# Row pairs of tiles 1 to 3 placed further apart in the merged instruction order

### What is the reference?

```python
h = x + merged @ w_out
q = (xt @ w_q)                                   # per head: two halves of 128
v1, i1 = lax.top_k(s1, 16); v2, i2 = lax.top_k(s2, 16)
top_s, sel = lax.top_k(cand, 16)                 # of the 256 sums
idx = jnp.take_along_axis(cand_idx, sel, axis=-1)
g = jax.nn.softmax(top_s, axis=-1)
ub = jnp.take(u, ib, axis=0)
act = jax.nn.gelu(jnp.einsum('pd,ped->pe', xb, ub), approximate=False)
vb = jnp.take(v, ib, axis=0)
out = jnp.einsum('pe,ped->pd', gb * act, vb)
```

### Which lines change?

Slots 128 to 511 (tiles 1 to 3) get places 3.9 us apart where all had 2.9 us. The stretch of the third group of dense stages (projection, mixers and feed of tiles 3 to 5) goes from 1.05 to 1.1, that of the fourth (tiles 6 to 8 and samples) from 1.25 to 1.15. The instructions are the same; their order on each engine differs.

```diff
-SLOT_US = 2.90
+PITCH = ((0, 2.9), (128, 3.9), (512, 2.9))
...
-        stretches = (1.3, 1.05, 1.05, 1.25)
+        stretches = (1.3, 1.05, 1.1, 1.15)
...
+        def pitch(p):
+
+            return [us for first, us in PITCH if p >= first][-1]
+
         def at_slot(p):
-            return start + p * SLOT_US + sum(extra for first, extra in gaps if p >= first)
+            us = sum((min(p, until) - first) * us for (first, us), (until, _) in zip(PITCH, PITCH[1:] + ((1e9, 0.0),)) if p > first)
+            return start + us + sum(extra for first, extra in gaps if p >= first)
...
         def done_at(t):
-            return v_at(t, tokens(t) - 1) + 2.0 * SLOT_US
+            return v_at(t, tokens(t) - 1) + 2.0 * pitch(P * t)
...
-                    yield at(t + 1, 0, 3.2 + 2.6 * part) if part < 2 else v_at(t, lanes * LANE * (part - 1)) + 4.0 * SLOT_US
+                    yield at(t + 1, 0, 3.2 + 2.6 * part) if part < 2 else v_at(t, lanes * LANE * (part - 1)) + 4.0 * pitch(P * t)
...
-                    yield v_at(t, lanes * c) + (5.0 * SLOT_US if c == 0 else 0.0)
+                    yield v_at(t, lanes * c) + (5.0 * pitch(P * t) if c == 0 else 0.0)
```

### What does the profiler show before the change?

The page is one execution under the profiler, slowest core; times in us unless marked ns, Lnnn a source line. Parts: engine busy times, 40 slices in busy tenths (PEclk is TensorE's granted clock), DMA queues, the critical chain, the costliest instruction groups (busy, mean ns, idle before and its releaser), DMA issues.

```text
span 4134.5 us, 40085 instructions
## 1 busy us (share of the span) xinstructions
PE 3062.2 (74%) x14004; PEld 1685.2 (41%) x14004; DVE 2434.9 (59%) x6237; ACT 717.4 (17%) x1573; POOL 2361.4 (57%) x2188
## 2 busy tenths in 40 slices
PE   8988448789967669878985767698965666656667
PEld 7877337677723236546762312244510000000111
DVE  3332893376778836357667856465566666665540
ACT  5451220243323200124221210000100000000000
POOL 0000341255667846456666766666677777777775
PEclk9999569899978789989996777698987777777999
DMA  4537878789999999899999999999999999999999
GB/s 151 170 127 275 259 236 304 250 326 414 414 344 378 352 374 410 327 348 397 413 412 349 369 354 401 386 408 412 412 397 409 409 409 406 409 407 373 409 409 351
DMA packets 458657, 1463.50 MB, mean 354 GB/s; under 512 B 52568, under 2 KB 139672, under 8 KB 438088
## 3 DMA queue, kind: packets, MB, share of 16 engines
q0 software_dynamic: 313344, 1140.99, 71.1%
q1 hardware_dynamic: 145112, 319.95, 21.3%
HBM read 1390.83 MB, written 71.11 MB: 354 GB/s over the span
## 4 chain that ended last, share of the span: by engine, by line
PE 33%; DMA 27%; POOL 21%; issue 8%; DVE 7%; ACT 2%; SPq 2%; POOLq 0%; DVEq 0%; ACTq 0%
DMA e_v_rows<-in_v,e_expT 18%; POOL e_v_rows L1849 11%; POOL e_u_rows L1839 10%; PE e_o_ps L2137 7%; PE O L1746 6%; PE X L1711 5%; DVE e_u_rows L2053 3%; PE X L1728 1%; PE X L848 1%; DMA jb_w<-in_w_big 1%; PE X L850 1%; PE X L849 1%; PE e_o_ps L848 1%; DMA n_st<-in_state 1%; PE e_o_ps L850 1%
## 5 line engine op out<-in xcount | busy, mean ns | idle before, releaser
L1839 POOL DMA_INDIRECT e_u_rows<-in_u,e_expert x1024 | 1122.1, 1096 | 1139.1 <-DVE e_dots L2053 477.0
L2137 PE MATMUL e_o_ps<-e_v_rows,e_zw 128*32 128x512 f32 x4352 | 1241.5, 766 | 580.3 <-DMA e_v_rows<-in_v,e_expT 567.0
L2053 DVE CUSTOM_DVE_ANT_0 e_u_rows<-e_u_rows,e_xn 128x1024 f32<-128x1024 f32 x1088 | 1325.8, 1219 | 548.9 <-DMA e_u_rows<-in_u,e_expert 427.7
L1849 POOL DMA_INDIRECT e_v_rows<-in_v,e_expT x1088 | 1174.2, 1079 | 597.2 <-PE e_o_ps L2137 317.1
L2137 PEld LDWEIGHTS e_o_ps<-e_v_rows,e_zw 128*32 128x32 f32 x4352 | 210.1, 124 | 1484.0 <-DMA e_v_rows<-in_v,e_expT 1142.4
L1746 PE MATMUL O<-f_oaT,f_ring 128*128 128x384 f32 (+2 forms) x1024 | 265.4, 414 | 2.4 <-issue 1.5
L802 DVE TENSOR_TENSOR jb_wl<-jb_w,jb_wh 128x512 fp32r<-128x512 f32 (+1 forms) x200 | 131.8, 687 | 183.7 <-ACT jb_wh L725 183.5
L1746 PEld LDWEIGHTS O<-f_oaT,f_ring 128*128 128x128 f32 x1024 | 176.6, 196 | 78.6 <-issue 12.2
L1711 PE MATMUL X<-f_oaT,f_ring 128*128 128x384 f32 (+2 forms) x512 | 135.9, 420 | 26.8 <-DMA f_ring<-in_w_feed 19.9
L725 ACT ACTIVATE jb_wh<-jb_w 128x512 fp32r<-128x512 f32 (+1 forms) x200 | 120.6, 628 | 160.6 <-PE X L850 66.4
L1711 PE MATMUL X<-f_obT,f_ring 128*128 128x384 f32 (+2 forms) x512 | 133.0, 414 | 17.9 <-DMA f_obT<-ob_cols 17.9
(11 more groups left out here) (312 smaller groups left out, 4539.9 us busy)
## 6 DMA issues: line engine op xcount, KB each, us to landing
f_ring<-in_w_feed SPq DMA_DIRECT2D x80, 1024.0 KB
jb_w<-in_w_big SPq DMA_DIRECT2D x48, 1024.0 KB, 8.7
ja_w<-in_w_big SPq DMA_DIRECT2D x24, 1024.0 KB, 5.1
e_v_rows<-in_v,e_expT POOLq DMA_INDIRECT x1088, 9.5
e_u_rows<-in_u,e_expert POOLq DMA_INDIRECT x1024, 9.6
z_feat<-jb_stage SPq DMA_DIRECT2D x64, 192.0 KB
e_sc<-scores SPq DMA_DIRECT2D x36, 256.0 KB, 6.5
z_feat<-ja_stage SPq DMA_DIRECT2D x32, 192.0 KB
```

The lines of the kernel that those rows point to most:

```text
L1839: pool.indirect_dma_start(u_ring[:, count % U_RING, :], None, u_dram, bass.IndirectOffsetOnAxis(ap=index, axis=0)).then_inc(u_got[count % ...
L1849: pool.indirect_dma_start(v_ring[:, count % V_RING, :], None, v_dram, bass.IndirectOffsetOnAxis(ap=expT[:, t % 2, n:n + 1], axis=0)).then_ ...
L2053: dve.tensor_tensor_reduce(u_ring[:, count % U_RING, :], u_ring[:, count % U_RING, :], xn[:, t % 2, :], 1.0, 0.0, ALU.mult, ALU.add, dots[ ...
L2137: last = pe.matmul(o_ps[32 * j:32 * (j + 1), cols], zw[:, part % 2, j, hot_col:hot_col + 32], v_ring[:, (first + j) % V_RING, cols], start ...
```

### How long did it take before?

| | before |
|---|---|
| median of 3 runs | 4153.2 us (4152.72 to 4165.62) |
| profiled execution | 4136.31 us, span 4134.5 us |
| mean granted TensorE clock | 0.841 of full speed |
| TensorE / VectorE / GpSimd busy | 74% / 59% / 57% of the span |
| moved by DMA | 1463.50 MB, mean 354 GB/s |
| gathers of rows (software queue) | 1140.99 MB, 71.1% of 16 engines' span |
| `e_u_rows` gathers | 1024, 1096 ns each on GpSimd |
| `e_v_rows` gathers | 1088, 1079 ns each on GpSimd |

### What was predicted before the run?

DMA was taken as full nearly throughout from 1800 us, TensorE and VectorE close behind. 356 us added in the tail less 287 given back, about 69, shaded to 50 for the gap: 4203 us, range 4120 to 4270.

### What happened to the run time?

The kernel now needs 1.6% more time.

| | before | after |
|---|---|---|
| median | 4153.97 us (4152.72 to 4165.62, 4 runs) | 4220.6 us (4217.19 to 4230.14, 4 runs) |
| ratio | | 1.0158, 95% interval 1.0133 to 1.0183 |
| span of the profiled execution | 4134.5 us | 4215.4 us |
| mean granted TensorE clock | 0.841 | 0.836 |
| moved by DMA | 1463.50 MB, mean 354 GB/s | 1463.50 MB, mean 347 GB/s |

The change made the kernel 67 us slower (1.6%). The two profiled executions differ by 81 us. Single executions of one kernel lie up to 25 us beside its median (the kernel before ran from 4129.26 to 4175.42 us beside the last two experiments), and its profiled execution, 4136.31 us, was some 18 us under its median. So the traces show where the time went, and the medians how much it was.

The account below looks back on a forecast made before the run.

Parts of the forecast that it names:

- some 137 fewer pairs: Last feed ends at slot 738 before and 601 after, so some 137 pairs leave the mixed stages and go behind them.
- 2.6 us for each of them: Row pairs alone: 77 pairs pass in 200 us, 2.6 us each; 137 pairs add 356 us at the end.
- 287 us: Mixed stages of tiles 3 to 8: they give back 287 us of the 356, estimated stage by stage.
- another 19 us: Ahead of tile 3's pairs: the gap of 31 us vanishes, so about 69 us slower is shaded to 50.
- The mechanism: Mixed stages: TensorE (167 of 200 us busy in a projection) and VectorE (170 in the mixer) leave DMA partly idle.
- The parts of the 287 us: Us given back: second projection 45, mixers 3 to 5 40, their feed 12, third projection 58, mixers 6-7 42, samples 50, last feed 40.
- the shares of 50 and 49 us: Second projection (tiles 3 to 5) and last feed: 45 of 50 us and 40 of 49 us given back.
- The seven shares: Full amounts in us, in order from second projection to last feed: 50, 50, 25, 75, 57, 57, 49.
- the forecast's sum before the gap: Whole kernel: 356 us added in the tail less 287 us given back, about 69 us slower.
- the way to a faster kernel: Mixer stretch, DMA share 0.97: stalls for rows could go, DMA stays full, end about 4110 us; chance of faster 0.25.

Follow-up runs that it names:

- the last two experiments: From the kernel before: slots 128 to 351 3.04 us apart and 352 to 735 2.7, 4110.6 us; then only the gap closed (128 to 351 at 3.04), 4125.57 us.

### Why was the prediction right?

The main cause, outright: the wide places take 136 of 615 row pairs (a pair is a gather of one `u` and one `v` row for each of 128 tokens, 1 MB) out of the mixed stages (those between 811 us and the end of the last feed, in which dense work and row pairs run side by side). There they had kept the DMA engines nearly full beside the dense work. The change puts them behind the last feed, where row pairs run alone and each costs 2.65 us, 361 us in all; the program gets back only 280 us ahead of them, because without the pairs the DMA engines run partly dry: their rate over the mixed stages falls from 381 to 360 GB/s at the same total of 1463.50 MB. That is 81 us between the two profiled executions and 67 us between the medians (4153.97 to 4220.6 us). With the wide pitch alone, and the stretches as before, the kernel was 69 us slower, so the pitch carries the change. In the opposite direction, with places closer than before in the late stages and a gap in the places closed, it was 44 us faster; the gap closed alone gave 29 us, and the intervals of these two kernels overlap.

Point by point:

- The forecast said that the dense stages would end with some 137 fewer pairs done, counted from the drawn places. It was 136. In the six other kernels too the count of slots ahead of the last feed's end in the plan gave the number of moved pairs in the trace to within 3.
- It said 2.6 us for each of them in the rows-alone stretch, 356 us. Measured: 2.65 us, 361 us.
- It said that the mixed stages would give back 287 us, since TensorE and VectorE are close behind DMA in them, and the closing of a gap of 31 us in the drawn places ahead of tile 3's pairs another 19 us: 306 us together, 50 us slower. Measured: 280 us together, the gap's gain contained in it, and 81 us between the traces. This is the term that was mis-sized, by 26 us. The mechanism held: TensorE's busy time in the projection of tiles 3 to 5 fell by 15 us and the stage by 16.
- The parts of the 287 us were further off than their sum and made up for each other, which is luck. The projection of tiles 3 to 5 gave back 16 us and not 45, the last feed 18 and not 40; the mixers of tiles 3 to 5 gave back 58 and not 40, mixers 6 and 7 67 and not 42. The first two were counted with too many pairs: the shares of 50 and 49 us stand for some 19 pairs each at 2.6 us, and 14 and 12 left. (The seven shares also add up to 363 us and not to 356.) The projection of tiles 6 to 8 (58 forecast, 59 measured) shows the mechanism best: DMA went from 402 to 371 GB/s, TensorE's wait for `v` rows from 39.6 to 4.6 us, and GpSimd's wait for VectorE to free `u` buffers from 54.8 to 102.5 us.
- The 19 us for the gap fit what was measured: with that gap alone closed the kernel was 29 us faster (ratio 0.9936, 0.9909 to 0.9964, which is 15 to 38 us). If the gap is worth the same beside the wide pitch, the thinning itself costs about 67 + 29 = 96 us, an estimate. Two kernels that kept the gap point the same way: thinned in mixers and samples alone, or in projections and feeds alone, they lost 31 and 78 us for 60 and 94 moved pairs, 0.71 us each, which is 96 us for 136. So it is chance that the forecast's sum before the gap, 69 us, is so near the 67 us measured with the gap closed.
- It named as the way to a faster kernel that thinner rows would take away waits of TensorE for rows and leave DMA full. Half of that came: the waits for rows did go. But DMA did not stay full without them; those waits were what a full DMA looks like from TensorE, and not what held it back.
- The predicted 4203 us lies 18 us under the measured 4220.6 us.

The stretches, the other half of the change, are no help: alone they made the kernel 42 us slower, with a gap of 65 us drawn into the feed of tiles 3 to 5, where the DMA share fell to 0.40 and 0.49 for 60 us. They add nothing to the pitch (69 us slower with the pitch alone, 67 with both). Part of the reason is that the wide pitch leaves no gap to be drawn; the gap's feed holds 18 of the 61 us of idle DMA time that the stretches alone added, and the cause of the rest is open.

What stays open: whether a pair's 2.65 us behind the last feed is set by the DMA engines or by GpSimd's issue. Both are nearly full there (DMA share 1.01 at 400 GB/s; GpSimd busy 1107 of 1478 us, and 303 us more between gathers with nothing to wait for). No run told them apart; the price of a moved pair is the same either way. Also open is whether pairs moved ahead of the last feed save time by themselves, beyond the closed gap. And whether a pair is dearer to take from a projection or feed than from a mixer: thinning only the former cost 78 us for 94 pairs, only the latter 31 us for 60, which the intervals don't separate safely.

### What carries over to other kernels?

Where a long memory-bound tail follows mixed stages, work for the tail is cheapest in the stages before it, as long as the memory system has room: count how many pieces stand ahead of the last dense stage in the program order, times the price of one in the tail, and set against it what the stages give back, which in both projections and the last feed here was little more than the fall of TensorE's busy time (15 us of 16, 47 of 59, 13 of 18). A wait of a compute engine for data in such a stage was no loss here while the DMA share was 1.0 (39.6 us of TensorE in the projection of tiles 6 to 8, at 402 GB/s); a stretch of the order with no transfers in it, like the gap here, is one, and shows as a dip in windows of 30 us that a mean over 200 us hides (a DMA share of 0.53 from 1699 to 1729 us, 0.90 from 1600 to 1800 us). With in-order engines and rings of eight buffers, thinly placed consumers throttled the gathers while the issuing engine stood free; whether a longer ring would help was not run.

### What did the runs show that I had not expected?

- The gap of 31 us in the drawn places cost 29 us of run time (15 to 38), though the dip it makes is only some 14 us of idle DMA (30 us at a share of 0.53). In the trace of the kernel without it, the dry time of the feed of tiles 3 to 5 (its length less its bytes at 400 GB/s) fell by 31 us. Besides the dip, the feed's slow start went too: in its second 30 us the DMA share was 0.82 before and 1.03 without the gap. TensorE's wait for the load of `ob_cols` at the feed's start fell from 17.9 to 0.6 us with it; why is not shown.
- A single wait can cost as much as many pairs: 21.80 us of GpSimd behind TensorE's row sums went with most of the loss in the mixers of tiles 3 to 5 when only mixers and samples were thinned.
- In the rows-alone stretch GpSimd, at 2.65 us for a pair, has 303 us of 1478 between gathers with no wait shown (0.3 us each), so the engine that issues is nearly as full as the ones that move the bytes.
